# Two decoder layers written out, with transposes, retention output and norm statistics one tile later

**Profiler page.** One profiled execution on the slowest core, in us unless ns is written; L12 is line 12 of the kernel. 1 busy time (PEld: TensorE's weight loads), 2 busy tenths in 40 slices (PEclk: granted clock), 3 DMA queues, 4 the chain that ended last, 5 costly groups with the idle time before them and its releaser, 6 DMA issues. The chain is left out here.

```text
span 1988.0 us, 27744 instructions
## 1 busy us (share of the span) xinstructions
PE 1946.7 (98%) x9368; PEld 1698.1 (85%) x9368; DVE 1137.6 (57%) x1516; ACT 777.2 (39%) x1090; POOL 11.0 (1%) x11
## 2 busy tenths in 40 slices
PE   7999999999999999999999999999999999999999
PEld 6888888888888888888878888888888888888888
DVE  6666667645656554345465566576465665534455
ACT  4444443434334432233335444444333444322334
POOL 2000000000000000000000000000000000000000
PEclk9999999999999999999999999999999999999999
DMA  5222222233332332323322222222333332333333
GB/s 184 77 80 74 75 75 95 81 106 96 96 127 96 96 106 87 115 97 106 96 93 85 65 75 85 65 96 91 97 100 101 118 105 93 100 99 103 106 97 127
DMA packets 65474, 192.02 MB, mean 97 GB/s; under 512 B 17200, under 2 KB 17456, under 8 KB 65328
## 3 DMA queue, kind: packets, MB, share of 16 engines
q1 hardware_dynamic: 65328, 190.17, 30.0%
HBM read 187.98 MB, written 2.16 MB: 96 GB/s over the span
## 5 line engine op out<-in xcount | busy, mean ns | idle before, releaser
L672 PE MATMUL bank<-h_high,w_high 128*128 128x512 f32 x2048 | 791.0, 386 | 15.1 <-DVE w_low L1005 11.0
L672 PE MATMUL bank<-h_low,w_high 128*128 128x512 f32 x2048 | 780.3, 381 | 0.0
L672 PE MATMUL bank<-h_high,w_low 128*128 128x512 f32 x2048 | 779.6, 381 | 0.0
L838 ACT ACTIVATE w_high<-raw 128x1024 fp32r<-128x1024 f32 x342 | 360.9, 1056 | 928.8 <-PE bank L672 927.0
L1005 DVE TENSOR_TENSOR w_low<-raw,w_high 128x1024 fp32r<-128x1024 f32 x342 | 417.8, 1225 | 66.0 <-ACT w_high L838 49.4
L672 PEld LDWEIGHTS bank<-h_high,w_high 128*128 128x128 f32 x2048 | 389.8, 190 | 71.3 <-issue 16.7
L672 PEld LDWEIGHTS bank<-h_high,w_low 128*128 128x128 f32 x2048 | 389.6, 190 | 56.0
L672 PEld LDWEIGHTS bank<-h_low,w_high 128*128 128x128 f32 x2048 | 389.6, 190 | 54.4
L672 PE MATMUL bank<-in_high,w_high 128*128 128x512 f32 x672 | 255.3, 380 | 0.4 <-DVE in_low L1139 0.4
L672 PE MATMUL bank<-in_low,w_high 128*128 128x512 f32 x672 | 254.7, 379 | 0.0
L672 PE MATMUL bank<-in_high,w_low 128*128 128x512 f32 x672 | 254.7, 379 | 0.0
(11 more groups left out here) (108 smaller groups left out, 1086.3 us busy)
## 6 DMA issues: line engine op xcount, KB each, us to landing
raw<-weights SPq DMA_DIRECT2D x343, 512.0 KB, 3.4
row<-rows SPq DMA_DIRECT2D x3, 768.0 KB, 4.7
xT<-x_t SPq DMA_DIRECT2D x8, 256.0 KB, 6.7
decay_sb<-decay SPq DMA_DIRECT2D x8, 256.0 KB, 3.9
out_t<-xT SPq DMA_DIRECT2D x8, 256.0 KB, 5.6
sgw<-spatial SPq DMA_DIRECT2D x3, 256.0 KB, 2.7
rot<-rotation SPq DMA_DIRECT2D x1, 512.0 KB, 8.7
pairs_by_token<-pairs SPq DMA_DIRECT2D x16, 4.0 KB, 4.9
```

The source lines that it names most:

```text
L672: return pe.matmul(o, w, m, start=start, stop=stop)
L838: act.activation(w_high[:, PART_SLOT[s], :, :], raw[:, s % RAW_SLOTS, :, :], ACT.Copy).then_inc(part_high_w.sem, 1)
```

**Starting point.**

- median of 3 runs: 1993.5 us (1992.83 to 1997.98)
- profiled execution, its own time: 1989.74 us
- its span: 1988.0 us
- TensorE (PE) busy: 1946.7 us, 98%
- VectorE (DVE) busy: 1137.6 us, 57%
- ScalarE (ACT) busy: 777.2 us, 39%
- granted TensorE clock, mean: 0.995 of full
- DMA: 192.02 MB, 97 GB/s

**Reference program.**

```python
for l in range(DEPTH):                       # DEPTH = 2
    h = rms_norm(x, g_mix[l])
    z = h @ w_in[l]
    qa, ka, va, ga, ub, vb, qc, kc, vc, gates = split_cols(z)
    ya = retention(qa, ka, va)               # 4 heads, then head norm and swish gate
    ...
    yb = spatial_gating(gelu(ub), gelu(vb), ...)
    ...
    for gi, (win, dil) in enumerate(DIL_PAIRS):      # 3 groups of 4 heads
        o, lse = dilated_window_attention(qc[:, :, gi], kc[:, :, gi], vc[:, :, gi], win, dil)
    wts = softmax(stack(lses), axis=0)               # combine by the softmax denominators
    yc = sum(wts[..., None] * stack(outs), axis=0)
    ...
    merged = gt[:, :, 0] * (ya @ w_branch[l, 0]) + gt[:, :, 1] * (yb @ w_branch[l, 1]) + gt[:, :, 2] * (yc @ w_branch[l, 2])
    x = x + merged @ w_o[l]
    h = rms_norm(x, g_ffn[l])
    gate, up = split(h @ w_gate_up[l], 2, axis=-1)
    x = x + (silu(gate) * up) @ w_down[l]
```

**Change tried.** Every engine's loop over the layers becomes an unrolled loop of the program that builds the kernel, with constant semaphore targets. In the schedule, the transposes of the probabilities and what follows them up to the attention output, the row statistic of the first key group, and the retention output with its head norm come one tile later. The statistic of the layer norm and its broadcast move from inside the first tile behind the norm into the second one. Weight slab 0 is loaded and split ahead of x, slab 1 behind x tile 4.

```diff
-            pre[t + (1, 4, 4)[j]] += [("rowstat", "ck", h, j), ("rowstd", "ck", h, j)]
+            pre[t + (2, 4, 4)[j]] += [("rowstat", "ck", h, j), ("rowstd", "ck", h, j)]
...
-        pre[t + 11] += [("ptrans", h, 0), ("ptrans", h, 1)]
-        pre[t + 12] += [("ptrans", h, 2), ("pv", h, 0), ("ptrans", h, 3)]
-        pre[t + 13] += [("pv", h, 1), ("pv", h, 2), ("high", "yc", h), ("low", "yc", h)]
+        pre[t + 12] += [("ptrans", h, 0), ("ptrans", h, 1)]
+        pre[t + 13] += [("ptrans", h, 2), ("pv", h, 0), ("ptrans", h, 3)]
+        pre[t + 14] += [("pv", h, 1), ("pv", h, 2), ("high", "yc", h), ("low", "yc", h)]
...
-        pre[t + 5] += [("rpv", h), ("ocopy", h), ("square", "r", h), ("split_sq", "r", h)]
-        pre[t + 6] += [("rowstat", "r", h), ("rowstd", "r", h)]
-        post[t + 6] += [("rowinv", "r", h)]
-        post[t + 7 + (h == HEADS - 1)] += [("rowscale", "r", h), ("high", "yr", h), ("low", "yr", h)]
+        pre[t + 6] += [("rpv", h), ("ocopy", h), ("square", "r", h), ("split_sq", "r", h)]
+        pre[t + 7] += [("rowstat", "r", h), ("rowstd", "r", h)]
+        post[t + 7] += [("rowinv", "r", h)]
+        post[t + 8] += [("rowscale", "r", h), ("high", "yr", h), ("low", "yr", h)]
...
         if i in AFTER_NORM:
             w = AFTER_NORM.index(i)
-            steps += [("main", i, 0, NORM_AT), ("stat", "n", w), ("rstd", "n", w), ("main", i, NORM_AT, KT),
-                      ("bcast", "n", w), ("keep_rstd", w)]
-        else:
+            steps += [("main", i, 0, KT), ("main", i + 1, 0, STAT_AT), ("stat", "n", w), ("rstd", "n", w),
+                      ("main", i + 1, STAT_AT, BCAST_AT), ("bcast", "n", w), ("keep_rstd", w),
+                      ("main", i + 1, BCAST_AT, KT)]
+        elif i - 1 not in AFTER_NORM:
             steps.append(("main", i, 0, len(BLOCKS[i])))
...
-NORM_AT = KT - 2
+STAT_AT, BCAST_AT = 3, KT - 1
...
             sp.dma_start(first_gain[:, :], gain_first).then_inc(first_gain_loaded, 16)
+            load(0, 0, 0)
             for n in range(KT):
                 sp.dma_start(xT[:, n, :], x_in[:, n, :]).then_inc(x_loaded[n], 16)
-                if n == 1:
-                    load(0, 0, 0)
+                if n == SECOND_SLAB_AT:
+                    load(0, 1, 1)
...
-            with sp.Fori(0, DEPTH) as layer:
-                base = layer_base(sp, layer)
+            for layer in range(DEPTH):
+                base = layer * STRIDE
...
-            with pe.Fori(0, DEPTH * STRIDE, STRIDE) as base:
-                pe.get_value_cache().nocache = True
+            for base in range(0, DEPTH * STRIDE, STRIDE):
+                seen_inputs.clear()
```

More of the change, by code:

```diff
@@ L110 @@
 SPLIT_AHEAD = 2
+SECOND_SLAB_AT = 4
 PROJECTION_EVENTS = []
@@ L447, in build @@
         x_loaded = [ctx.enter_context(nc.semaphore(f"x_loaded{n}")) for n in range(KT)]
[L449 to L454, removed]
         def by_phase(dst, src, other, permuted):
@@ L614, in _ @@
             sp.dma_start(first_gain[:, :], gain_first).then_inc(first_gain_loaded, 16)
+            load(0, 0, 0)
             for n in range(KT):
                 sp.dma_start(xT[:, n, :], x_in[:, n, :]).then_inc(x_loaded[n], 16)
-                if n == 1:
-                    load(0, 0, 0)
+                if n == SECOND_SLAB_AT:
+                    load(0, 1, 1)
             sp.dma_start(ident[:, :], ident_in).then_inc(ident_loaded, 16)
-            for s in range(1, RAW_SLOTS):
+            for s in range(SPLIT_AHEAD, RAW_SLOTS):
                 load(0, s, s)
@@ L849, in _ @@
             act.wait_ge(first_gain_loaded, 16)
+            split(0, 0)
             for n in range(KT):
@@ L855, in _ @@
                 act.activation(sq[:, n % 2, :], xT[:, n, :], ACT.Square).then_inc(squared.sem, 1)
[L856 to L861, removed]
+                if n == SECOND_SLAB_AT + 1:
+                    split(0, 1)
+            for base in range(0, DEPTH * STRIDE, STRIDE):
                 for kind, *key in STEPS:
```

**After the run.** Run time stayed within half a per cent, up by 0.37%.

The changed kernel takes 2004.76 us (2003.59 to 2005.94, 6 runs) against 1995.63 us for the kernel before (1992.83 to 1999.72, 6 runs): ratio 1.0037, 95% interval 1.002 to 1.0055. Timed again in a later session it stood at 1.008 (1.0056 to 1.0104) to the kernel before. It is slower by 0.4 to 0.8%.

What follows compares the result with a forecast made beforehand. The prediction took TensorE, busy for 98% of the span, as the bound. It summed 1993.5 + 7 + 2 - 5 - 3 + 2.5 = 1997 us and leaned to 1996 us, 8 in 10 between 1981 and 2006 us.

Steps and rivals of the forecast that it cites:

- The transposes gain nothing and cost 0.9 us a head: Attention: TensorE still idles for the eviction of tile t+10 and does the transposes later; 8 x 0.9 = 7 us lost.
- The longer waits drop the clock once or twice more: Attention: longer idle stretches of TensorE may drop its clock once or twice more, 2 us lost.
- The way to 2006 us: Slower end: each lengthened stall and each norm's stall drops the clock, 1.7 us each at some six more places.
- The loop's end gives 5 us: End of the layer loop: of 4.15 us idle plus 1.7 us at half clock, 0.8 us stays; 5 us won.
- The start gives 3 us: Kernel start: TensorE begins before 11.0 us, the second tile covers the 3.1 us sum-of-squares wait; 3 us won.
- The norm's broadcast costs 1.2 us at four places: Behind four norms: the third tile's bank waits for copy and eviction; less 2.1 us of present waits, 2.5 us lost.
- Waits without register arithmetic may shorten VectorE's chain: VectorE: constant wait targets may shorten its chain; reason for leaning from 1997 to 1996 us.

**Why the prediction was right or wrong.**

The prediction was 1996 us, no change, within 1981 to 2006 us. The changed kernel takes 2004.76 us, 0.37% over the kernel before (0.2 to 0.55%): inside the range, near its upper end, and slower where no change had been called likeliest. Of the 8.8 us over 1996, 2.1 us are the kernel before itself, from whose 1993.5 us the sum started.

**The main cause.** Moving the probability transposes one tile later removes no wait, and takes 0.98 us of useful work out of each one. VectorE does its work in order, and its queue has the weighting of the probabilities ahead of the eviction of tile t+10, whose bank TensorE needs for tile t+12. In the changed kernel tile t+10's last matmul ended at 88.43 us, but its eviction ran only at 95.78 us, behind the weighting. TensorE waited for it eight times, 24.6 us in all, where it had waited 17.1 us for the weighting before, and the granted clock fell at seven of these waits instead of three. With only the weighting put behind the eviction in the changed kernel, all eight waits vanished and it stood at 0.9911 to the kernel before instead of 1.0037 (1.008 when timed again). With the transposes moved alone in the kernel before, the ratio was 1.008. With the transposes and the row statistic that stands beside them put back in the changed kernel, it went from 1.008 to 1.0035 on one chip. By the medians this move is the larger part of the loss there, not all of it.

The Trainium skill, page "DVE: scalar operands, raw-bit mode, write accounting and state across instructions", section "Flops that outlive an instruction", says that "the DVE's queue is one in-order queue". The trace agrees: an eviction whose tile was finished waited for 7.35 us (95.78 - 88.43), though VectorE stood idle until 91.91 us, waiting for the exchanged maxima.

**Point by point.**

- *The transposes gain nothing and cost 0.9 us a head, 7 us.* Right in mechanism and size: the eight waits grew by 24.6 - 17.1 = 7.5 us, and the first tile behind one started at 96.86 us, 0.05 us after the eviction's end at 96.81. With the move undone on another chip, the eight waits took 16.5 us against 21.4 us in the changed kernel beside it, 4.9 us less.
- *The longer waits drop the clock once or twice more, 2 us.* The mechanism was right, the size was off, and this term carried most of the miss. The clock fell four more times and for longer once; by the mean granted clock in ten microseconds around each wait that is 13.6 us of lost work against 5.1, so 8.5 us. That is one pair of executions: with the transposes at their old place the clock fell at three, four and five of the eight waits in three profiles, in the changed kernel at seven in both of its profiles. The way to 2006 us that the prediction named, drops behind the lengthened waits and the norm's, is in the main what happened: the norm's new waits brought one drop of two (after 2.53 us, not after 2.28).
- *The loop's end gives 5 us.* Too much. The idle time went from 4.15 to 0.31 us, better than the 0.8 us foreseen to stay. But the half clock behind it was not won: it came back 14 us later, behind the norm's new wait of 2.53 us. With the loops alone written out the kernel stood at 0.9991 (0.9978 to 1.0004), a gain of 1.5 us and of 4.4 us at most.
- *The start gives 3 us.* Too much as well. TensorE began at 8.41 us instead of 10.96 us, and the wait for the sum of squares (3.1 us) went. But slab 1 was split ahead of the last x tiles (2.30 us on VectorE, from 15.95 us on), and TensorE waited 0.72, 2.97 and 0.76 us for the low parts of x tiles. Layer one's first query tile started 1.0 us later than before; without the norm's wait of 2.28 us it would have started 1.3 us earlier, so about 1.3 us, not 3.
- *The norm's broadcast costs 1.2 us at four places, 2.5 us net.* Too small: 2.28, 2.53 and twice 0.86 us, together 6.5 us, less the 2.1 us of before, 4.4 us. The sum was loose too: 0.69 + 0.69 - 0.65 gives 0.7 us a place, not 1.2, and four at 1.2 us less 2.1 us give 2.7. The step that failed counted only a copy and an eviction between the broadcast and the next tile. In the feed-forward part these two are all, and TensorE waits 0.86 us. In the mixing part, VectorE also takes the low part of the next weight slab (two of them in 2.35 us) behind that eviction, and the tile needs the first. In layer one of the changed kernel:

```profile
30.91 0.69 DVE L1082 TENSOR_TENSOR work<-bank,norm_rstd 128x512 f32<-128x512 f32 x1
31.52 2.35 DVE L998 TENSOR_TENSOR w_low<-raw,w_high 128x1024 fp32r<-128x1024 f32 x2
...
32.88 0.45 PE L667 MATMUL bank<-h_high,w_high 128*128 128x512 f32 x1 [2.28 <-DVE w_low L998]
```

- *Waits without register arithmetic may shorten VectorE's chain.* They did not: from the first operation of the weighting to the last it took 3.94 us before (90.85 to 94.79) and 3.95 us after (91.91 to 95.86). With no gain there, the sum would have been left at 1997.

The retention output moved a tile later was not in the sum, rightly: from the third head's query tile to the fourth's, the kernels take 25.94 and 25.96 us.

The terms of start, loop and norm nearly cancel in these two traces (+1.0 us at layer one's start, -1.2 us at the loop's end), so the loss there is that of the attention stretches. With the transposes and the row statistic put back, where 1.0035 stayed, the largest new waits are the norm's: they grow to 3.92 and 4.18 us when the statistic is back at its old tile. How much the norm's move costs by itself is open, as it was not tried alone.

**What to carry to other kernels.**

A profile names the last releaser of a wait, not all that stands behind it. Before a consumer is moved out of a wait, look in the producer's in-order queue for what comes next: here the eviction behind the weighting gated TensorE as hard as the weighting did, and one changed place in that queue moved the time by more than the whole change had (to 0.987 or 0.983 of the changed kernel's, by its two ratios). Work that fills a gap (0.98 us of transposes) costs its own time when it is moved out of the gap and the gap stays.

Steps that share banks move as a group. With the transposes alone put back, the row statistic stood right behind them, waited up to 2.56 us for a bank, and the kernel was slower still (1.0136); with the statistic put back too it stood at 1.0035.

**What the runs showed of the hardware that was not expected.**

The length of a wait did not tell whether the clock would fall. In the kernel before, it fell after 1.87 us of idle time (at 220.44 us) and not after 2.06 or 2.24 us; in the changed kernel it did not fall after 3.16 us (at 1087.64 us), but did after 2.68 us (at 226.50 us). The two levels are plain in the rows, matmuls 0.43 us or 0.22 us apart. The Trainium skill, page "TensorE: Matmul & The Clock Gate", section "What's actually happening", gives the idle level as 1.2 GHz and the busy one as 2.4 GHz. The trace agrees: the starts lie twice as far apart at the lower level.

The same kernel before took 1995.6 us in the first session, and 1980.7 and 1983.8 us on two chips in later ones. The exchange's write into memory, which lies in the chain that ends in the weighting, took 4.9 and 5.2 us to land in the two profiles of the first session, 4.3 to 4.6 us in the four of the second, and 5.0 and 4.5 us in the two of the third. So it differs within a session too, and that it explains the difference between sessions is not shown.
